# Computing one down-projection unit by token halves, and splitting only the weight tiles a unit uses, in a two-layer encoder trunk

**Profile.** One profiled execution on the slowest core, in us unless ns is written; L12 is line 12 of the kernel. 1 busy time (PEld: TensorE's weight loads), 2 busy tenths in 40 slices (PEclk: granted clock), 3 DMA queues, 4 the chain that ended last, 5 costly groups with the idle time before them and its releaser, 6 DMA issues.

```text
span 1633.3 us, 23688 instructions
## 1 busy us (share of the span) xinstructions
PE 1594.1 (98%) x9384; PEld 1544.4 (95%) x9384; DVE 1046.8 (64%) x1620; ACT 662.2 (41%) x1068; POOL 81.1 (5%) x50
## 2 busy tenths in 40 slices
PE   6999899999999999999999999999999999999998
PEld 5999889989999999999999888798999999999998
DVE  5433665776775587477654666677677747756764
ACT  4532224453343244144332666555424414423431
POOL 3000100000000000000122221000000000000000
PEclk9999999999999999999999999999999999999999
DMA  4122002222222122212223211031231221221222
GB/s 139 52 65 53 26 26 66 60 70 62 69 76 78 58 72 85 71 52 72 84 69 91 56 41 39 12 91 53 65 89 54 84 71 52 72 84 52 78 78 77
DMA packets 197293, 108.11 MB, mean 66 GB/s; under 512 B 5536, under 2 KB 195104, under 8 KB 197184
## 3 DMA queue, kind: packets, MB, share of 16 engines
q1 hardware_dynamic: 195520, 104.61, 22.8%
q0 software_dynamic: 288, 1.57, 0.3%
q10 hardware_dynamic: 1376, 0.42, 0.1%
HBM read 99.51 MB, written 3.15 MB: 63 GB/s over the span
## 4 chain that ended last, share of the span: by engine, by line
PE 92%; DVE 4%; ACT 1%; issue 1%; DMA 1%; ACTq 0%; DVEq 0%
PE unit_ps L574 15%; PE unit_ps L576 14%; PE unit_ps L575 14%; PE unit_ps L875 13%; PE unit_ps L876 13%; PE unit_ps L877 13%; PE unit_ps L1042 2%; PE misc_ps L1009 1%; PE misc_ps L574 1%; PE misc_ps L576 1%; PE misc_ps L575 1%; PE unit_ps L769 1%; DMA w_raw<-in_ab_w_in 1%; DVE w_lo L1491 1%; DVE negmax L1979 1%
## 5 line engine op out<-in xcount | busy, mean ns | idle before, releaser
L875 PE MATMUL unit_ps<-h_pair,w_hi 128*128 128x384 f32 x1232 | 412.9, 335 | 6.8 <-ACT t L1350 4.4
L877 PE MATMUL unit_ps<-h_pair,w_lo 128*128 128x384 f32 x1232 | 411.6, 334 | 0.0
L876 PE MATMUL unit_ps<-h_pair,w_hi 128*128 128x384 f32 x1232 | 411.6, 334 | 0.0
L574 PE MATMUL unit_ps<-pair_b,w_hi 128*128 128x384 f32 x960 | 322.8, 336 | 7.2 <-DVE w_lo L1491 5.0
L576 PE MATMUL unit_ps<-pair_b,w_lo 128*128 128x384 f32 x960 | 320.9, 334 | 0.0
L575 PE MATMUL unit_ps<-pair_b,w_hi 128*128 128x384 f32 x960 | 320.8, 334 | 0.0
L875 PEld LDWEIGHTS unit_ps<-h_pair,w_hi 128*128 128x128 f32 x1232 | 231.2, 188 | 9.5 <-ACT t L1350 5.7
L876 PEld LDWEIGHTS unit_ps<-h_pair,w_hi 128*128 128x128 f32 x1232 | 231.3, 188 | 0.0
L877 PEld LDWEIGHTS unit_ps<-h_pair,w_lo 128*128 128x128 f32 x1232 | 231.2, 188 | 0.0
L574 PEld LDWEIGHTS unit_ps<-pair_b,w_hi 128*128 128x128 f32 x960 | 180.2, 188 | 9.4 <-DVE w_lo L1491 6.3
L1127 ACT ACTIVATE w_hi<-w_raw 128x1024 fp32r<-128x1024 f32 (+3 forms) x83 | 78.7, 948 | 255.3 <-PE unit_ps L576 193.2
(11 more groups left out here) (255 smaller groups left out, 2045.9 us busy)
## 6 DMA issues: line engine op xcount, KB each, us to landing
w_raw<-in_w_gate SPq DMA_DIRECT2D x22, 512.0 KB, 3.9
w_raw<-in_w_up SPq DMA_DIRECT2D x22, 512.0 KB, 5.2
w_raw_more<-in_w_gate SPq DMA_DIRECT2D x22, 512.0 KB, 3.9
w_raw_more<-in_w_up SPq DMA_DIRECT2D x22, 512.0 KB, 5.2
w_raw<-in_w_down SPq DMA_DIRECT2D x24, 384.0 KB, 3.5
w_raw_more<-in_w_down SPq DMA_DIRECT2D x24, 384.0 KB, 3.5
w_raw<-in_ab_w_in SPq DMA_DIRECT2D x16, 512.0 KB, 4.0
w_raw<-in_c_w_in SPq DMA_DIRECT2D x12, 512.0 KB, 3.9
```

The costliest lines, as they stand in the source:

```text
L574: pe.matmul(out, w_hi, m_hi, start=start, stop=False)
L875: pe.matmul(out, hi, m_hi, start=starts and k == 0, stop=False, skip_group_check=True)
L876: pe.matmul(out, hi, m_lo, start=False, stop=False, skip_group_check=True)
L877: last = pe.matmul(out, lo, m_hi, start=False, stop=k == HK - 1, skip_group_check=True)
```

**Starting point.**

| | before |
|---|---|
| median of 3 runs | 1635.52 us (1631.54 to 1636.36) |
| profiled execution: time, span | 1636.16 us, 1633.3 us |
| TensorE busy | 1594.1 us (98%) |
| VectorE, ScalarE, GpSimd busy | 1046.8, 662.2, 81.1 us (64%, 41%, 5%) |
| chain that ended last | PE 92%, DVE 4%, ACT 1%, issue 1%, DMA 1% |
| mean granted TensorE clock | 0.997 |

**Computes.**

```python
def c_mixer(x, norm_g, w_in, qn_g, kn_g, w_out):
    h = rms_norm(x, norm_g)
    q, k, v = jnp.split(h @ w_in, [ATTN_HEADS * HEAD_DIM, (ATTN_HEADS + KV_HEADS) * HEAD_DIM], axis=-1)
    ...
    return x + o @ w_out

def swiglu_ffn(x, norm_g, w_gate, w_up, w_down):
    h = rms_norm(x, norm_g)
    return x + (jax.nn.silu(h @ w_gate) * (h @ w_up)) @ w_down

def trunk(...):
    for i in range(DEPTH):
        x = (ab_mixer if i % 2 == 0 else c_mixer)(x, ...)
        x = swiglu_ffn(x, ffn_norm[i], ffn_w_gate[i], ffn_w_up[i], ffn_w_down[i])
    return x
```

**Modification.** The last down unit of layer 0's last chunk is computed one token half after the other, with a signal after each. VectorE scales, adds and splits each half by itself, and ScalarE makes each half's hi part. The first attention unit waits for the first half's scaling (its PSUM bank), then for the last tile's first half, and for the second half only where its own second half begins. ScalarE's and VectorE's weight splits for the next unit move behind the second half. Beside it, the split of the o units' weights and of the first three c_out units' covers 5, 6, 6 and 3, 2, 2 tiles, where before it covered 8.

```diff
+for _j, _t in enumerate(EARLY_KT):
+    DEPTH[BASE["c"] + C_UNITS.index(("o", _j, _j * P))] = _t
+    DEPTH[BASE["c_out"] + _j] = KT - _t
...
+            def down_halves(n, out, pair, tiles):
+                for h in range(2):
+                    for k in range(tiles):
+                        last = product3(out[:, h, :], unit_hi(n)[:, k, :], unit_lo(n)[:, k, :],
+                                        pair[:, k, 0, h * HALF:(h + 1) * HALF],
+                                        pair[:, k, 1, h * HALF:(h + 1) * HALF], k == 0, k == tiles - 1)
+                    last.then_inc(unit_done if h else last_half, 1)
...
-                        if layer == 0 or c < len(CHUNKS) - 1:
+                        if layer == 0 and c == len(CHUNKS) - 1 and j == KT - 1:
+                            down_halves(n + j, down_banks(layer, j), pair, tiles)
+                        elif layer == 0 or c < len(CHUNKS) - 1:
...
-            pe.wait_ge(unit_read, reads(BASE["c"] - 1))
+            pe.wait_ge(c_scaled, 1)
...
+                    if j == 0 and slot == 4:
+                        pe.wait_ge(y_scaled, KT * len(CHUNKS))
...
-                        if j == 0:
+                        if j == 0 and k == KT - 1 and half == 0:
+                            pe.wait_ge(c_lo, 1)
+                        elif j == 0:
                             pe.wait_ge(h_lo, KT + k + 1)
...
+                    if r is not None and f == KT - 1:
+                        column = cols[:, COL[gain] + f:COL[gain] + f + 1]
+                        act.wait_ge(c_added, 1)
+                        act.activation(pair[:, f, 0, 0:HALF], x[:, f, 0:HALF], ACT.Copy, scale=column).then_inc(c_hi, 1)
+                        act.wait_ge(unit_read, reads(n))
+                        act.activation(pair[:, f, 0, HALF:], x[:, f, HALF:], ACT.Copy, scale=column).then_inc(h_hi, 1)
+                        act.wait_ge(sq_summed, KT * r + f - 1)
+                        ahead(n)
+                        act.activation(T[2 + f % 2][:, :], x[:, f, :], ACT.Square).then_inc(sq_ready, 1)
+                    elif r is not None:
...
+            def last_halves(n, r, gain, pair):
+                f = KT - 1
+                column = cols[:, COL[gain] + f:COL[gain] + f + 1]
+                for h in range(2):
+                    tokens = slice(h * HALF, (h + 1) * HALF)
+                    if h:
+                        dve.wait_ge(unit_done, n + 1)
+                    else:
+                        dve.wait_ge(last_half, 2)
+                        dve.wait_ge(unit_read, reads(n - 1))
+                    dve.tensor_tensor(T[1][:, tokens], down_banks(0, f)[:, h, :], rstd[:, h, :], ALU.mult).then_inc(
+                        y_scaled if h else c_scaled, 1)
...
+                    dve.tensor_tensor(x[:, f, tokens], x[:, f, tokens], T[1][:, tokens], ALU.add).then_inc(
+                        unit_read if h else c_added, 1)
...
+                    dve.scalar_tensor_tensor(pair[:, f, 1, tokens], x[:, f, tokens], column,
+                                             pair[:, f, 0, tokens].bitcast(F32), ALU.mult, ALU.subtract).then_inc(
+                                                 h_lo if h else c_lo, 1)
...
+                    if r is not None and f == KT - 1:
+                        last_halves(n, r, gain, pair)
+                        ahead(n)
+                        break
```

More of the change, by code:

```diff
@@ L436, in trunk_kernel @@
         input_passed = sem("input_passed")
+        c_scaled, c_added, c_hi, c_lo = sem("c_scaled"), sem("c_added"), sem("c_hi"), sem("c_lo")
         y_turned, y_first, y_second = sem("y_turned"), sem("y_first"), sem("y_second")
@@ L1332, in out_projection @@
                     n = BASE[seg] + f
-                    if f < KT - 1 or r is not None or seg == f"down1{len(CHUNKS) - 1}":
+                    if f < KT - 1 or seg == f"down1{len(CHUNKS) - 1}":
                         ahead(n)
-                    if r is not None:
+                    if r is not None and f == KT - 1:
[8 more added lines that the diff above has]
+                    elif r is not None:
                         finish(KT * r + f, reads(n), r, gain, pair, f, f % 2)
@@ L1806, in project @@
                 f, n = KT - 1, BASE[seg] + KT - 1
-                dve.wait_ge(last_half, layer + 1)
+                dve.wait_ge(last_half, 2 * layer + 1)
                 dve.tensor_tensor(x[:, f, first], unit_ps[:, n % 2, 0, 0:HALF], x[:, f, first], ALU.add).then_inc(x_half, 1)
@@ L1841, in last_tile @@
                     else:
-                        dve.wait_ge(last_half, 3)
+                        dve.wait_ge(last_half, 4)
                         dve.wait_ge(unit_read, reads(n - 1))
@@ L1849, in last_tile @@
                 first_copied(KT - 1)
+            def last_halves(n, r, gain, pair):
[10 more added lines that the diff above has]
+                        y_scaled if h else c_scaled, 1)
+                    if h:
+                        dve.wait_ge(y_scaled, KT * len(CHUNKS))
+                    else:
+                        dve.wait_ge(c_scaled, 1)
+                    dve.tensor_tensor(x[:, f, tokens], x[:, f, tokens], T[1][:, tokens], ALU.add).then_inc(
+                        unit_read if h else c_added, 1)
+                    if h:
+                        dve.wait_ge(unit_read, reads(n))
+                        dve.wait_ge(h_hi, KT * (r // 2) + f + 1)
+                    else:
+                        dve.wait_ge(c_added, 1)
+                        dve.wait_ge(c_hi, 1)
+                    dve.scalar_tensor_tensor(pair[:, f, 1, tokens], x[:, f, tokens], column,
+                                             pair[:, f, 0, tokens].bitcast(F32), ALU.mult, ALU.subtract).then_inc(
+                                                 h_lo if h else c_lo, 1)
             def down(layer, c, q, r=None, gain=None, pair=None):
@@ L1867, in down @@
                     dve.tensor_tensor(x[:, f, :], x[:, f, :], T[1][:, :], ALU.add).then_inc(unit_read, 1)
-                    last = r is not None and f == KT - 1
                     if stored and f:
                         first_copied(f - 1)
-                    if not last:
-                        ahead(n)
+                    ahead(n)
                     if r is not None:
@@ L1875, in down @@
                         gain_lo(KT * (r // 2) + f, gain, pair, f)
-                    if last:
-                        ahead(n)
             def ffn(layer, acts, nxt):
```

**Estimate beforehand.** TensorE was taken to bound the kernel, busy 98% of the span. The terms -3.6 + 0.6 - 0.3 = -3.3 us, or 0.2%, gave a forecast of 1632.2 us, range 1629.0 to 1635.8.

**After the run.** Run time stayed within half a per cent, up by 0.21%.

| | before | after |
|---|---|---|
| median, runs of this comparison | 1637.20 us (14 runs) | 1640.63 us (14 runs) |
| ratio to before, 95% interval | | 1.0021 (1.0012 to 1.0029): slower |
| the same two kernels compared again | 1636.03 us (23 runs) | 1638.29 us (12 runs), 1.0018 (1.0008 to 1.0029) |
| profiled execution: time, span | 1636.16, 1633.3 us | 1641.22, 1639.4 us |
| its mean granted TensorE clock | 0.997 | 0.992 |

What follows compares the result with a forecast made beforehand.

Steps and rivals of the forecast that it cites:

- The gap: Handoff from last down unit to first attention unit: TensorE's 2.04 us idle goes; with its low clock, 3.6 us gone.
- the low clock behind the gap: After the handoff gap: granted clock 0.62 over 4.3 us, costing 1.6 us, would go with the gap.
- The wait at the column sums: Norm's column sums in first attention unit: TensorE waits about 0.6 us for GpSimd, probably too short to lower the clock much.
- The shorter splits: Weight splits around the output projection: at most 1.8 us of TensorE's waits, about 0.3 us gain expected.
- The other side: Strongest way to no gain: column-sums wait of 2 us, clock falls there, 3.6 us given back, ending about 1636 us.

**Why the prediction was wrong.**

The main cause of the slowdown is TensorE's clock behind two waits that the change made longer: 1.83 us at the norm's column sums, where 0.6 was forecast, and 2.14 us in one piece at the output projection, where there had been 0.3 and 1.5. In the two profiles of the changed kernel these two places cost 3.1 and 1.4 us more than before. In the comparison in which the clocks of both kernels are on record, low clock cost an estimated 9.3 us in the changed kernel's executions and 4.8 us in those of the kernel before, and the rest of the span was 1.6 us shorter (1628.6 to 1627.0 us). Together that is the 0.2% that it is slower. The traces explain only a part of those 1.6 us: the wait of 1.83 us has taken the place of the gap of 2.04, and the shorter splits gave 0.26.

Of the 8.4 us between the forecast of 1632.2 us and the 1640.63 us measured, 1.7 lie in the time before: 1635.52 us in its first 3 runs, 1637.20 in 14. The other 6.7 are the change: 3.3 us faster forecast, 3.4 us slower measured.

**The gap.** The forecast was that TensorE goes on at once when the unit is computed by halves. That was right: the 2.04 us are gone. That the low clock behind the gap would go with it, 1.6 us, was half right. It isn't bound to the gap in every execution: a kernel with only the shorter splits had the same 2.0 us gap and kept full clock behind it.

**The wait at the column sums: the step that failed.** I put it at about 0.6 us, "probably too short to lower the clock much", since GpSimd's last sum was to end where it had ended before, 5.8 us after the down unit's last product. It ended 7.0 us after it (845.68 against 838.70). So the wait was 1.83 us, and the clock then stood at 0.51 for 6.4 us, 3.1 us lost. In that execution the wait and its clock together, 4.9 us, were more than the 3.6 us that the gap had cost; the stretch around the handoff, from the last down unit to the third attention unit's weight split, grew by 1.45 us. The length was mis-sized because I let VectorE's scaling and adding by halves end sooner than before. The first half's addition reads two operands from SBUF while GpSimd adds the previous square; it took 1.62 us in place of 0.56 us, and ended 0.4 us after GpSimd. So the second half was taken up 1.3 us late, and the weight split and the square stood behind it. By these rows the slow addition makes 1.06 us of the 1.2 that the wait was longer than forecast; that is an estimate, since no run took the overlap away by itself. The Trainium skill ("SBUF — State Buffer", section "SBUF: two separate sides") says that GpSimd and VectorE share a port pair, and that whichever starts first of a GpSimd operation that reads SBUF and a VectorE operation with two SBUF inputs keeps it for the whole instruction. The trace agrees: GpSimd had started at 836.36, VectorE's addition at 837.11 ended at 838.73, after GpSimd's end at 838.31. The trace of the kernel before could have told me: a weight split of 1.22 us that started while GpSimd's sum was running took 2.85 us there.

That this wait is what costs the time at the handoff was tested. With GpSimd's last sum cut to 2 tokens the wait was 0.2 us, no low clock followed, the stretch around the handoff was 3.5 us shorter and the kernel equal to before (0.9998, interval 0.9989 to 1.0008). With nothing changed but the order of ScalarE's square and its weight split, the wait was 0.7 us, no low clock followed, the stretch was 4.1 us shorter, and the kernel again equal to before (1.0002, 0.9992 to 1.0012) where the full change is at 1.0018 (1.0008 to 1.0029) and 1.0021 (1.0012 to 1.0029); the intervals just meet. Both profiles also lack the low clock at the output projection, by chance as it seems, since the wait of 2.1 us was there. The cleanest test took both places away, with the square first and the full weight splits of the output projection put back: 0.9999 (0.9990 to 1.0008), in one comparison with the full change at 1.0018.

**The shorter splits.** I expected 0.3 us from splitting only the weight tiles that a unit uses, since the full unit's split behind the short ones doesn't move. It doesn't, and in a profile where the clock held, with the square put first, the stretch from the third attention unit to the end of the output projection was 0.26 us shorter than before: so far the mechanism was right. What I left out is that the short unit starting earlier turns two waits (1.8 us in all, 1.5 the longest) into one of 2.14 us, and that low clock followed that one in three of five profiles, 1.6 to 1.7 us each, but the two shorter waits in none of three. With the short splits alone the stretch was 1.55 us longer.

**The other side.** The sentence for no gain named the mechanism, a wait of 2 us at the column sums with the clock falling there, and priced it at 1636 us. It was too cheap: it left out the output projection, and it gave the new wait the old gap's low clock (0.62 over 4.3 us) where two profiles showed 0.51 over 6.4 and 7.0 us and only the third about as little (0.63 over 4 us).

The Trainium skill ("TensorE: Matmul & The Clock Gate", section "HAM oscillation — how this bites in real kernels") describes the pattern: waits between bursts of matmuls put TensorE back to its lower clock, and the next burst starts there. The trace agrees as to the order: 0.51 behind the wait, against 1.00 ahead of it. But the waits of that section's example are longer, about 3 to 5 us, and here low clock followed a wait of 0.7 us once, and none followed one of 2.0 us; what decides in a given execution stays open.

**What stays open.** Neither part alone is clear of noise (halves alone 1.0007, short splits alone 1.0004, both intervals hold 1). Both profiles of the changed kernel also lost 3.1 us ahead of the change, in code that is the same, to low clock in different places. The kernels with one part alone lost about as much there (2.9 and 3.0 us), in part or wholly in the same places as the changed kernel; with the square put first the handoff began 0.9 us later than in the kernel before, and with the full splits put back as well 1.1 us earlier. So the places recur from kernel to kernel, and which of them an execution has isn't explained. With both places mended (square first, full splits in the output projection) the mean clock is that of before (0.9968 against 0.9970), so in the mean no low clock of the change's own is left ahead of it; but how much of the changed kernel's 4.5 us lies there can't be told from two profiles. That mended kernel was also no faster than before (0.9999), although its handoff has no gap: low clock followed its remaining wait of 0.7 us in the profiled execution. Its interval allows a gain of up to 1.6 us, so a small one isn't excluded.

**What to carry to other kernels.**

Taking out a wait of the engine that sets the time is worth only what the next wait behind it leaves: follow the next dependency (here the last square and its sum) with durations from rows in which the same engines run at the same time, not with halves of the old ones. Price each TensorE wait with the clock behind it, and distrust a change that merges two short waits into one long one. When a critical producer and work for later stand in one queue, put the producer first: with ScalarE's square and weight split swapped the kernel was level with before again (1.0002, against 1.0018 and 1.0021).

**What the runs showed of the hardware.**

- TensorE's granted clock stood at one of two levels: 1.00, or about 0.5 (2.4 and 1.2 GHz); the low stretches took 3.4 us (0.52) in some windows and 6.4 to 7.0 us (0.51) in others. After a wait of about 2 us a spell came in some executions and not in others of the same code: behind the old handoff gap in one profile of two, behind the wait of 2.1 us in three of five, behind the wait of 1.8 us at the column sums in three of three, behind that of 0.7 us there in one of two, and behind the two waits of 0.3 and 1.5 us at the output projection in none of three.
- A VectorE instruction with both inputs in SBUF that started while GpSimd's sum ran ended after that sum: an addition of 0.56 us ended 0.4 us after it and took 1.62 us in all six profiles with the halves, a weight split of 1.22 us ended 1.1 us after it and took 2.85 us in the kernel before. A scaling with one input in PSUM took 0.55 us beside the same sum, as it did alone.
- Executions of one kernel differ by their number of such spells: what low clock cost lay between 3.3 and 8.2 us in 33 executions of the kernel before, in steps as coarse as the clock's third digit, and between 6.5 and 14.8 us in 14 of the changed one (in the last comparison 1.6 to 8.2 us in 23, and 4.9 to 13.1 us in 12). A mean of many executions is needed for a change of 0.2%, and one profile can show a difference in code that is the same.
